# Recurrence and prompt attention of a two-layer decoder step: two blocks against one, with turned keys and queries in other homes

**Profiler page.** The page is one execution under the profiler, slowest core; times in us unless marked ns, Lnnn a source line. Parts: engine busy times, 40 slices in busy tenths (PEclk is TensorE's granted clock), DMA queues, the critical chain, the costliest instruction groups (busy, mean ns, idle before and its releaser), DMA issues. The chain is left out here.

```text
span 1966.7 us, 37010 instructions
## 1 busy us (share of the span) xinstructions
PE 1865.3 (95%) x15057; PEld 1721.1 (88%) x15057; DVE 1140.4 (58%) x1851; ACT 787.8 (40%) x1543; POOL 666.1 (34%) x452
## 2 busy tenths in 40 slices
PE   6999789999899999999999997999998999999999
PEld 6988566988699999999999874679977999999998
DVE  5588767554545455555537876765455454545453
ACT  4564366443434131313146633654445322323131
POOL 2432436240133333333323333553202333333331
PEclk8999889999999999999999998999999999999999
DMA  4221520434532222222222223222353222222221
GB/s 162 86 67 44 171 63 23 117 94 119 148 98 68 86 86 86 87 86 72 80 77 71 71 83 119 66 64 79 102 177 105 84 73 80 86 86 86 87 77 58
DMA packets 196054, 175.69 MB, mean 89 GB/s; under 512 B 11388, under 2 KB 189358, under 8 KB 195758
## 3 DMA queue, kind: packets, MB, share of 16 engines
q1 hardware_dynamic: 195778, 173.30, 28.9%
q10 hardware_dynamic: 108, 0.03, 0.0%
HBM read 162.67 MB, written 10.62 MB: 88 GB/s over the span
## 5 line engine op out<-in xcount | busy, mean ns | idle before, releaser
L389 POOL TENSOR_TENSOR WX<-RAW,WX 128x2048 fp32r<-128x2048 f32 (+1 forms) x46 | 210.9, 4584 | 353.5 <-ACT WX L385 353.5
L2617 DVE TENSOR_TENSOR sq<-sq 128x288 f32<-128x288 f32 x128 | 156.6, 1229 | 198.2 <-ACT sq L2582 198.2
L389 POOL TENSOR_TENSOR m_wl<-RAW,m_wh 128x2048 fp32r<-128x2048 f32 x36 | 165.2, 4588 | 309.4 <-ACT m_wh L385 309.4
L399 PE MATMUL bank<-UH,m_wh 128*128 128x288 f32 x640 | 188.7, 295 | 0.0
L401 PE MATMUL bank<-UH,m_wl 128*128 128x288 f32 x640 | 188.6, 295 | 0.0
L400 PE MATMUL bank<-UL,m_wh 128*128 128x288 f32 x640 | 188.4, 294 | 0.0
L401 PE MATMUL bank<-UH,WX 128*128 128x288 f32 x576 | 170.3, 296 | 0.0
L399 PE MATMUL bank<-UH,WX 128*128 128x288 f32 x576 | 170.3, 296 | 0.0
L400 PE MATMUL bank<-UL,WX 128*128 128x288 f32 x576 | 170.3, 296 | 0.0
L2636 DVE TENSOR_TENSOR OT<-bank,rstd 128x288 f32<-128x288 f32 x128 | 58.1, 454 | 186.3 <-PE bank L401 186.3
L2639 DVE TENSOR_TENSOR XT<-XT,OT 128x288 f32<-128x288 f32 x128 | 157.1, 1227 | 4.4
(11 more groups left out here) (394 smaller groups left out, 5326.2 us busy)
## 6 DMA issues: line engine op xcount, KB each, us to landing
RAW<-in_w_up SPq DMA_DIRECT2D x32, 1024.0 KB, 5.3
RAW<-in_w_down SPq DMA_DIRECT2D x32, 1024.0 KB, 5.0
RAW<-in_w_in SPq DMA_DIRECT2D x20, 1024.0 KB, 5.0
R<-in_cache_nsa_kv SPq DMA_DIRECT2D x128, 64.0 KB
HT<-in_cache_nsa_kv SPq DMA_DIRECT2D x128, 64.0 KB, 2.7
RAW<-in_w_in SPq DMA_DIRECT2D x8, 792.0 KB, 4.5
R<-in_cache_nsa_kv SPq DMA_DIRECT2D x48, 128.0 KB, 2.4
out<-R SPq DMA_DIRECT2D x10, 512.0 KB, 4.7
```

Of the source, the lines that this page charges most:

```text
L389: eng.tensor_tensor(S.granule(S.wl, i, w), S.granule(S.raw, i, w), S.granule(S.wh, i, w).bitcast(F32), ALU.subtract).then_inc(sem(S.name + ...
L399: pe.matmul(out, wh[:, c, cols], ah[:, c, n], start=(c == 0), stop=False)
L2617: dve.tensor_tensor(relu[n % 4], relu[n % 4], relu[n % 4], ALU.mult).then_inc(sem("relu_squared"), 1)
```

**Timings so far.**

| what | before |
|---|---|
| median of 3 runs | 1968.38 us (1966.4 to 1973.83) |
| the profiled execution's own time | 1968.48 us |
| span of the profile | 1966.7 us |
| TensorE (PE) busy | 1865.3 us, 95% of the span |
| VectorE (DVE) busy | 1140.4 us, 58% |
| ScalarE (ACT) busy | 787.8 us, 40% |
| GpSimd (POOL) busy | 666.1 us, 34% |
| 238 to 249 us: PE busy, granted PE clock | 4.99 us of 11.00, 0.66 |
| 249 to 257 us: PE busy, granted PE clock | 7.24 us of 8.00, 0.75 |
| 270 to 283 us: PE busy, granted PE clock | 13.00 us of 13.00, 1.00 |

**Computes.**

```python
def step(S, inp):                                   # recurrence, chunks of 32 tokens
    qe_n, kd_n, v_n, dec_n = inp
    o_n = jnp.einsum('bhcd,bhde->bhce', qe_n, S)
    S = dec_n[..., None] * S + jnp.einsum('bhcd,bhce->bhde', kd_n, v_n)
    return S, o_n
...
o = o_intra + jnp.moveaxis(o_inter, 0, 1)
o = rms_norm(o, out_gain) * jax.nn.sigmoid(g)
...
o = (o_cmp.reshape(shp) * gates[..., 0:1] + o_slc.reshape(shp) * gates[..., 1:2]
     + o_win.reshape(shp) * gates[..., 2:3])        # attention branches, joined by gates
```

**Change tried.** The recurrence and the attention become one block. Keys and rotated queries are turned around the last state updates, keys two tiles at a time (8 turns in place of 10), all kept by ScalarE; the five turns of plain queries come after the first two units' scores and are kept by VectorE. The last tile's outputs use banks 6 and 7 in place of 2 and 3, its intra and inter products come behind unit 0's scores, and its norm behind unit 0's exponential. `kd` and `hg` change places, so that the turned arrays cover `hq`, `hf` and `kd`, and `hg` stays whole until it has been used; the probabilities move onto the first half of `R2`, where the sample states were, and wait for those states' stores.

```diff
             hf = cut(HH * N).rearrange("p (h n) -> p h n", h=HH)
+            kd = cut(HH * N).rearrange("p (h n) -> p h n", h=HH)
             hg = cut(HH * N).rearrange("p (h n) -> p h n", h=HH)
-            kd = cut(HH * N).rearrange("p (h n) -> p h n", h=HH)
...
-            cut = cutter(R2, 4096)
+            cut = cutter(R2)
             probs = [cut(2 * 512) for _ in range(4)]
...
-            TURNS = [(k, t) for t in range(TT) for k in range(3)]
+            TURNS = [(2, 0), (2, 2), (1, 3), (2, 4), (1, 2), (1, 1), (1, 0), (1, 4)]
+            TURN_BANKS = (0, 1, 0, 1, 2, 0, 1, 2)
+            PLAIN_BANKS = (4, 5, 4, 5, 4)
...
 @block.tensor
+                    def turn(u):
+                        k, t = TURNS[u]
+                        if k == 1:
+                            pe.wait_ge(sem("pool_done"), 4 * (t + 1))
+                        if u < 2:
+                            pe.wait_ge(sem("hg_kd_kept" if u else "hg_masked"), NT)
+                        elif u == 4:
+                            pe.wait_ge(sem("hg_out_kept"), 3)
+                        else:
+                            pe.wait_ge(sem("turn_kept"), max(x for x in range(u) if TURN_BANKS[x] == TURN_BANKS[u]) + 1)
+                        for x, o, n in turn_parts(k, t):
+                            ins = pe.transpose(bank[TURN_BANKS[u]][:, o:o + n], x, ident[0:n, 0:n])
+                        ins.then_inc(sem("turned"), 1)
...
                     ins.then_inc(sem("hg_out_turned"), 1)
+                    turn(0)
+                    turn(1)
                     updates(3)
                     turn_outputs(2)
-                    intra(3)
-                    inter(3)
-                    turn_outputs(3)
+                    for u in range(2, len(TURNS)):
+                        turn(u)
+                    for n in range(NA + LAG + 1):
+                        if n < NA:
+                            att_scores(n)
+                        if n == 0:
+                            intra(3)
+                            inter(3)
+                        if n == 1:
+                            for t in range(4):
+                                turn_plain(t)
+                        if n == 2:
+                            turn_plain(4)
+                            turn_outputs(3)
+                        if LAG <= n < NA + LAG:
+                            turn_probs(n - LAG)
+                        if n > LAG:
+                            values(n - LAG - 1)
...
 @block.scalar
                     keep_kd(3)
+                    act.activation(gate, win_tok[:, :, 256:WINW], ACT.Exp, scale=-1.0).then_inc(sem("gate_exp"), 1)
                     norm_samples()
                     keep_outputs(2)
-                    keep_outputs(3)
+                    for u, (k, t) in enumerate(TURNS):
+                        act.wait_ge(sem("turned"), u + 1)
+                        out, x = turn_views(k, t, bank[TURN_BANKS[u]])
+                        act.activation(out, x, ACT.Copy, scale=SCALE if k < 2 else 1.0).then_inc(sem("turn_kept"), 1)
+                    for n in range(NA + LAG + 2):
...
+                            if n in (0, 2):
+                                act.wait_ge(sem(f"s_hg_stored{n // 2}"), 32)
...
+                        if n == 0:
+                            keep_outputs(3)
...
 @block.vector
                     states(3)
                     finish(2)
-                    finish(3)
+                    dve.wait_ge(sem("gate_exp"), 1)
+                    step(dve, dve.tensor_scalar(gate, gate, 1.0, None, ALU.add), "dve_done")
+                    dve.reciprocal(gate, gate).then_inc(sem("gate_made"), 1)
+                    for n in range(NA + LAG):
...
+                            dve.tensor_reduce(nmax[:, 2 * n:2 * n + 2], both, AX, ALU.max, negate=True).then_inc(sem("maxed"), 1)
+                        if n < 2:
+                            keep_plain(2 * n)
+                            keep_plain(2 * n + 1)
+                        if n == 2:
+                            keep_plain(4)
+                            finish(3)

```

More of the change, by code:

```diff
@@ L1260, in layer @@
-            free.extend(over)
             OTN = OT[:, 0:NG, :]
@@ L1395, in _ @@
                 @block.sync
                 def _(sp):
+                    for h in range(HH):
+                        sp.dma_start(S0[:, h], state_hgrn[bass.ds(l, 1), :, h].rearrange("o b d e -> d (o b) e")
+                                     ).then_inc(sem("s0_loaded"), 16)
+                    sp.dma_start(p_nsa[bass.ds(l, 1)].rearrange("o b (t p) k h d -> p (o b t) (k h d)", p=P),
+                                 kv_tok[:, 0:NT, :]).then_inc(sem("nsa_stored"), 16)
+                    sp.dma_start(s_nsa[bass.ds(l, 1)].rearrange("o b t k h d -> (o b t) (k h d)"),
+                                 kv_tok[0:NS, NT, :]).then_inc(sem("rows_stored"), 16)
@@ new lines, in _ @@
+                    for s in range(2):
+                        sp.wait_ge(sem("hg_state"), SAMPLES[s] + 1)
+                        for h in (2 * s, 2 * s + 1):
+                            sp.dma_start(s_hg[bass.ds(l, 1), :, h].rearrange("o b d e -> d (o b) e"), S0[:, h]
+                                         ).then_inc(sem(f"s_hg_stored{s}"), 16)
+                    sp.wait_ge(sem("hg_state"), PROMPT[-1] + 1)
+                    sp.dma_start(p_hg[bass.ds(l, 1), 0].rearrange("o h d e -> d (o h) e"), SR[:, :, 4 * NT % NST, :]
+                                 ).then_inc(sem("p_hg_stored"), 16)
@@ L1397, in _ @@
+                    sp.wait_ge(sem("hg_out_turned"), NT + 1)
                     for k in range(2):
@@ L1401, in _ @@
                     sp.wait_ge(lasting_sem("pages_loaded"), 16)
-                    sp.wait_ge(sem("turned"), len(TURNS))
+                    sp.wait_ge(sem("plain_turned"), TT)
                     for i in range(NRAW):
                         load_chunks(sp, i)
-                    sp.wait_ge(sem("s_hg_stored"), 16 * HH)
+                    for s in range(2):
+                        sp.wait_ge(sem(f"s_hg_stored{s}"), 32)
+                    sp.wait_ge(sem("p_hg_stored"), 16)
                     sp.wait_ge(sem("rows_stored"), 48)
-                @block.gpsimd
@@ L1409, in _, with scores, updates, sample_updates @@
-                def _(pool):
-                    pool.wait_ge(sem("gate_made"), 1)
-                    for n in range(NA):
+                @block.tensor
+                def _(pe):
+                    def scores(t):
+                        r, c = rows_of(t), tokens_of(t)
+                        s, k = (bank[0], bank[1]) if t < NT else (bank[2], bank[3])
+                        if 1 <= t < NT:
+                            pe.wait_ge(sem("hg_masked"), t)
+                            pe.wait_ge(sem("hg_kd_kept"), t)
+                        for h in range(HH):
+                            ins = pe.matmul(s[0:r, h * r:(h + 1) * r], hf[:, h, c], hq[:, h, c], start=True, stop=True)
+                        ins.then_inc(sem("hg_scores" if t < NT else "hg_s_scores"), 1)
+                        for h in range(HH):
+                            ins = pe.transpose(k[0:r, h * P:(h + 1) * P], kd[:, h, c], ident)
+                        ins.then_inc(sem("hg_turned" if t < NT else "hg_s_turned"), 1)
+                    def updates(t):
+                        if t:
+                            pe.wait_ge(sem("hg_state"), PROMPT[t])
+                        pe.wait_ge(sem("hg_kd_kept"), t + 1)
+                        for h in range(HH):
+                            for j in range(NCK):
+                                rr = slice(j * CH, (j + 1) * CH)
+                                ins = pe.matmul(bank[4 + j][:, h * P:(h + 1) * P], kdt[rr, h, :],
+                                                hi_tok[rr, t, h * P:(h + 1) * P], start=True, stop=True)
+                        ins.then_inc(sem("hg_updates"), 1)
+                    def sample_updates(s):
+                        pe.wait_ge(sem("hg_state"), SAMPLES[s])
+                        pe.wait_ge(sem("hg_s_kd_kept"), 1)
+                        pe.wait_ge(sem("hg_apart"), HH)
+                        for h in (2 * s, 2 * s + 1):
+                            for g in range(2):
+                                rr = slice(g * CH, (g + 1) * CH)
+                                ins = pe.matmul(bank[4 + 2 * (h % 2) + g][:, :], kds[rr, h, :], VmS[rr, h], start=True, stop=True)
+                        ins.then_inc(sem("hg_updates"), 1)
+                    def intra(t):
+                        pe.wait_ge(sem("hg_masked"), t + 1)
+                        if t == NT - 1:
+                            pe.wait_ge(sem("hg_state"), PROMPT[t] + 1)
+                        elif t:
+                            pe.wait_ge(sem("hg_out_kept"), t)
+                        else:
+                            pe.wait_ge(sem("hg_s_masked"), 1)
+                        for h in range(HH):
```

(182 more changed lines are left out.)

381 lines of the change are left out of this document (73 added, 308 removed).

**Estimate beforehand.** Chains of waits, no engine, bound the changed part. First scores about 14 us sooner, less 4 to 5 us given back, leave 9 to 10 us a layer, 19 us in two: likeliest 1949 us, range 1942 to 1958.

**Outcome.** Faster: a run takes 1.2% less time than it did.

The changed kernel takes 1947.01 us (median of 4 runs, 1945.29 to 1949.37) against 1971.11 us (4 runs, 1966.4 to 1974.75) for the kernel before; one run more than in the table before moved that median from 1968.38 us. The ratio is 0.988, 95% interval 0.9852 to 0.9907: about 24 us faster, between 18 and 29.

A forecast was written before the change was run, and what follows sets the result against it.

The forecast's parts named there:

- Chains of waits are the limit where the change acts: Around layer 0's last state updates to first scores (236.0 to 256.9 us): no engine is the limit, chains of waits are.
- First scores near 243 us instead of 256.9: Layer 0's attention start: ten turns moved beside the state updates bring the first scores about 14 us sooner.
- 4 to 5 us given back in the first four units, for the norm and the plain copies: First four attention units: ScalarE's 3 us norm, five plain copies and the last output product take back 4 to 5 us.
- 9 to 10 us a layer: Recurrence and attention of each layer: net gain left of about 14 us after taking off 4 to 5 us.
- All that follows moves up whole: From the fourth attention unit on: old cadence, everything after in order behind it and moved up whole; two layers give 19 us.
- The clock as a rival cause: Rival from the experiments: the gain is TensorE's higher clock from denser order, 5 us a layer or more; no chance given.
- The way to a slower result: Interleaved part at lower clock, last states and norm delayed, first units stalled: 4 us a layer lost, 1976 us; slower 0.03.

**Why the prediction was right in direction and too small by a fifth or more.**

**The main cause.** The change is worth about 24 us (1971.11 to 1947.01 us; ratio 0.988, 0.9852 to 0.9907), since work that stood behind the recurrence's last state update now runs beside it. The stretch from the projection's last product to attention's last value product shrank from 132.7 and 132.3 us (132.9 and 132.3 in a second profile) to 120.1 and 120.3 (118.4 and 120.0). On average that is 12.8 us a layer, 25.7 in two layers. Taken apart by runs, with the averages of this stretch: both blocks joined but everything in the old order, 131.1 us, and 1970.64 us of kernel time, no change (ratio 0.9996, 0.9982 to 1.001). The eight turns moved beside the state updates as well, 124.0 us, and 1954.55 us (0.9918, 0.990 to 0.9935). The recurrence's last products and norm moved under the first attention units too, which is the change itself, 119.7 us and 1947.01 us. So the early turns give about 7 us a layer and the tail under the first units 4. The joining is left with about 1, which comes from one profile (3.1 us less in layer 0, 0.3 more in layer 1) and which the kernel's time does not show. About 3 of these 12 to 13 us are TensorE's higher clock, which the denser order brings with it (see below).

**Chains of waits are the limit where the change acts: right.** VectorE's state chain is 4.22 us before and after, and TensorE's busy time in 238 to 249 us went from 4.99 to 9.98 us of 11 with the same number of products in the whole kernel.

**First scores near 243 us instead of 256.9: the mechanism was right, the term was mis-sized.** They came at 240.7 us, 16.2 us sooner and not 14. The prediction had priced ScalarE's eight copies at 0.60 us each, 4.8 us, plus about 2.5 us of hand-overs through the banks. The first two took 1.10 us, a wait for TensorE 1.63 us, and the last six 2.77 us together, 0.46 apiece: 3.9 us of copies and 1.6 us of waiting. Two of the six are of smaller shapes, and copies that stand ready overlap: four of 0.60 us, one of 0.38 and one of 0.28, the times of such shapes standing alone, would add up to 3.1 us. The Trainium skill (ScalarE: Activation LUTs, What ACT_TABLE_LOAD costs) states 186 ns and 0.833 ns an element for an activation with immediate scale and bias, with about 93 ns of overlap between neighbours. By that, six copies of 2432 elements a partition in all take 2.7 us, an estimate which the 2.77 us of the trace agree with. TensorE was also faster than the rows it was read from: the sixteen transposes for four of these turns took 2.04 us, at a clock of 1.00; in the kernel before four of them took 1.09 us at the start of its turns, where the clock was 0.75 over the stretch.

**4 to 5 us given back in the first four units, for the norm and the plain copies: too much, and in part for another reason.** 16.2 us at the first scores were 13.3 us at unit 5 and 13.3 at the end of layer 0's attention, so 2.9 us were given back. 1.3 us of it went before any norm or copy: VectorE came to unit 0's mask 2.5 us after the start of the scores (1.2 us before the change), because the third tile's gating and the gates' reciprocal still stood behind the state chain, up to 243.24 us. The prediction had no term for that. At unit 0's exponential the lead was 15.0 us (244.86 against 259.82), and at unit 1's, behind the norm (2.9 us of ScalarE, 246.20 to 249.07), 12.5 us (248.95 against 261.42). By unit 4 it was 13.2 us again. The plain copies added little that shows: VectorE made the first two between two maxima (245.61 to 246.90) while ScalarE was at unit 0's exponentials and the norm, and unit 1's maximum was ready at 248.51, before the norm ended. The prediction added what ran at the same time.

**9 to 10 us a layer: the failed term.** It should have been 12 to 13; its two wrong parts, 14 for 16.2 and 4 to 5 for 2.9, both made the gain too small. That the predicted 1949 us lies near the measured 1947 is in part luck: it was taken off 1968.38 us, and the kernel before runs at 1971.1 to 1971.9 us in the later and longer series. The change is 24.1 and 26.5 us in two series, where 19 were forecast.

**All that follows moves up whole: nearly right on average, wrong in a single pair of profiles.** Over two profiles of each kernel, the two layers' stretches are 25.7 us shorter and the spans 24.0 us. In the first pair 13.3 us at the end of layer 0's attention were 9.8 us at the start of layer 1's last projection products. 2.5 us of this went in the start of the output projection, where the granted clock fell to 0.50 of full speed, the lower level of 1.2 GHz, after a wait of 1.76 us; the kernel before had the same wait and stayed at 1.00. A second profile of each turned it round: the changed kernel held 1.00 and the kernel before fell to 0.69. Read from one pair, the clock looks like a cost of the change; it is scatter of 1 to 3 us at each place. The Trainium skill (TensorE: Matmul & The Clock Gate, What's actually happening) says that the clock gate follows how busy TensorE has been recently and that its effect varies from run to run; the two pairs of profiles agree with the second, at 15.0 to 17.6 us for one stretch.

**The clock as a rival cause.** The denser order does hold TensorE at full clock where it was at 0.66 to 0.87. That is the smaller part of the gain: with idle products put into the waits of the kernel before, the clock was 1.00 from 238 to 257 us, and the last updates (2.09 to 1.17 us), the `inter` products (1.66 to 1.08), the last transposes (1.12 to 0.60) and the turns up to the first scores (7.6 to 5.9) were 3.7 us shorter in layer 0, and 2.7 us in layer 1. That is an estimate of about 6 us in the two layers, of the 25.7. The kernel took 1974.21 us, slightly more than before (ratio 1.0017); the idle work overran its waits, so no run measures the clock's share by itself.

**The way to a slower result** (turns that delay the last states, units stalled on banks and stores) didn't occur. The last updates started at 235.92 us against 236.01, the clock was 1.00 from 238 us on, and the new waits for the sample states' stores show in none of the longest waits from 238 to 257 us.

**Left open.** Between attention's last value products and the last sample products, the changed kernel's profiles lose 0.7 to 1.6 us a layer (195.3 and 195.2 us in the first profile, 194.4 and 194.0 before; 196.0 and 195.7 in the second, 194.5 and 195.0 before). One piece is a wait of 0.64 us for the window cache's rows at 495.56 us; the rest was not taken apart.

**What to carry to other kernels.**

A serial chain on one engine is a place to put other work, more than a thing to shorten: look for what is ready by then, here transposes whose inputs were long done, and move buffers so that it may be written there. Here joining two blocks gave nothing until the order within was changed. When parts of what is given back fall on different engines in the same time, take the longest and not the sum.

**What the runs showed of the hardware.**

- One place with the same work and waits ahead of it can run at either clock level: the stretch from the sample attention's last transpose to the second weight granule of the output projection took 15.0 to 15.1 us at a clock of 1.00, and 16.5 to 17.6 us when it fell, in profiles of both kernels. In the seven profiles with that stretch unchanged it fell in both layers or in neither. Two single profiles can therefore differ by 4 us and more without a cause in the code; spans of one kernel were 1942.1 and 1947.6 us, and 1966.7 and 1970.9.
- Idle products did hold the clock at 1.00 where they were put, and cost at least what they gave: each showed as two products in the trace (40 for 20), 0.12 us apiece, so 22 of them filled 5.18 us, more than the wait of 2.98 us they were put in.
